# Attention masks added by TensorE in one head group, a later load of one tile's rows, and one reordered product in a hybrid decoder layer

**Profiler page.** One profiled execution on the slowest core, in us unless ns is written; L12 is line 12 of the kernel. 1 busy time (PEld: TensorE's weight loads), 2 busy tenths in 40 slices (PEclk: granted clock), 3 DMA queues, 4 the chain that ended last, 5 costly groups with the idle time before them and its releaser, 6 DMA issues.

```text
span 1619.8 us, 29044 instructions; the slowest of 8 cores (1610.3 to 1619.8 us)
## 1 busy us (share of the span) xinstructions
PE 1486.3 (92%) x8416; PEld 766.6 (47%) x8416; DVE 763.9 (47%) x1252; ACT 660.3 (41%) x2064; POOL 805.3 (50%) x814
## 2 busy tenths in 40 slices
PE   3989999979999899988789999999999999999997
PEld 1445555546665455544334444444444444444443
DVE  2635666557777677888632322330320411403553
ACT  3835555545555566666522222243013022032222
POOL 3736666657677677877622112136126044064443
PEclk9999999989999999999999999999999999999999
DMA  6970111491111723546682102078330333001221
GB/s 161 227 171 24 37 51 49 63 146 45 49 47 44 145 81 98 119 97 129 109 140 79 46 7 66 26 117 131 52 53 1 52 52 50 3 14 24 74 68 72
DMA packets 94056, 122.28 MB, mean 75 GB/s; under 512 B 14032, under 2 KB 73296, under 8 KB 93904
## 3 DMA queue, kind: packets, MB, share of 16 engines
q0 software_dynamic: 45808, 48.93, 20.8%
q1 hardware_dynamic: 48096, 71.50, 14.4%
HBM read 150.19 MB, written 19.14 MB: 105 GB/s over the span
## 4 chain that ended last, share of the span: by engine, by line
PE 77%; DMA 6%; DVE 6%; issue 5%; ACT 3%; POOL 2%; DVEq 0%; SPq 0%; ACTq 0%; POOLq 0%
PE pz L701 45%; PE ps L701 21%; PE pt L706 4%; DMA sb_wb<-w_in 3%; DMA sb_rtb<-rtabs 2%; PE po L701 2%; DVE sb_tB L1321 1%; DVE sb_qkf L1347 1%; PE ps L891 1%; ACT sb_tB L1145 1%; ACT sb_E L1178 1%; PE po L908 1%; DVE sb_mg L1375 0%; DMA scr_att<-sb_ut 0%; ACT sb_kst L1160 0%
## 5 line engine op out<-in xcount | busy, mean ns | idle before, releaser
L701 PE MATMUL pz<-sb_wb,sb_hT_own 128*128 128x512 bf16 x1664 | 394.0, 381 | 0.1
L1494 POOL TENSOR_TENSOR sb_aT<-sb_rl 128x512 bf16<-128x512 f32 x128 | 133.8, 1048 | 244.0 <-ACT sb_rl L1059 243.9
L701 PEld LDWEIGHTS pz<-sb_wb,sb_hT_own 128*128 128x128 bf16 x1664 | 176.9, 113 | 138.7 <-issue 4.8
L1595 POOL TENSOR_TENSOR sb_tA<-sb_tA,sb_tB 128x512 f32<-128x512 f32 x117 | 175.8, 1502 | 124.1 <-DVE sb_tB L1321 112.5
L701 PE MATMUL ps<-sb_wdn,sb_aT 128*128 128x512 bf16 x1024 | 223.9, 379 | 0.0
L701 PE MATMUL pz<-sb_actT,sb_wu 128*128 128x512 bf16 x1024 | 222.0, 379 | 0.0
L1059 ACT ACTIVATE sb_rl<-pz 128x512 f32<-128x512 f32 x128 | 76.4, 597 | 308.5 <-PE pz L701 303.1
L1416 DVE TENSOR_TENSOR sb_x_t<-ps,sb_x_t 128x512 f32<-128x512 f32 x64 | 44.1, 691 | 274.5 <-PE ps L701 274.1
L701 PEld LDWEIGHTS pz<-sb_actT,sb_wu 128*128 128x128 bf16 x1024 | 100.1, 98 | 120.1
L701 PEld LDWEIGHTS ps<-sb_wdn,sb_aT 128*128 128x128 bf16 x1024 | 99.6, 98 | 117.5
L701 PE MATMUL pz<-sb_wb,sb_hT_pre 128*128 128x512 bf16 x464 | 115.0, 393 | 33.7 <-DMA sb_wb<-w_in 20.9
(11 more groups left out here) (200 smaller groups left out, 2305.8 us busy)
## 6 DMA issues: line engine op xcount, KB each, us to landing
sb_wb<-w_in POOLq DMA_DIRECT2D x15, 1024.0 KB, 22.4
sb_tab<-atabs SPq DMA_DIRECT2D x69, 128.0 KB, 2.6
scr_att<-sb_ut SPq DMA_DIRECT2D x32, 264.0 KB, 2.1
sb_xt<-x_pre SPq DMA_DIRECT2D x16, 512.0 KB, 11.4
sb_xt<-x_own SPq DMA_DIRECT2D x16, 512.0 KB, 4.3
sb_wu<-w_up POOLq DMA_DIRECT2D x8, 1024.0 KB, 13.7
sb_wdn<-w_down POOLq DMA_DIRECT2D x8, 1024.0 KB, 19.0
y<-sb_ot SPq DMA_DIRECT2D x16, 512.0 KB, 2.6
```

Of the source, the lines that this page charges most:

```text
L701: ins = pe.matmul(out, l, r, start=(i == 0), stop=(i == n - 1))
L1494: pool.tensor_tensor(out=k.aT[:, j, tg * 512:(tg + 1) * 512], in0=k.rl1[u % 2][:], in1=k.rl1[u % 2][:], op=ALU.mult).then_inc(k.e_aT, 1)
L1595: pool.tensor_tensor(out=k.tA[i % 3][:], in0=k.tA[i % 3][:], in1=k.tB[i % 3][:], op=ALU.add).then_inc(k.b_add, 1)
```

**Old kernel.**

- time, median of 3: 1620.28 us (1620.21 to 1621.04)
- profiled execution: 1620.9 us; span of its slowest core 1619.8 us
- spans of the 8 cores: 1610.3 to 1619.8 us, granted clock 0.987 to 0.989
- TensorE (PE) busy: 1486.3 us, 92%
- VectorE (DVE) busy: 763.9 us, 47%
- ScalarE (ACT) busy: 660.3 us, 41%
- GpSimd (POOL) busy: 805.3 us, 50%
- DMA moved: 122.28 MB, mean 75 GB/s
- chain that ended last: PE 77%, DMA 6%, DVE 6%, issue 5%, ACT 3%, POOL 2%

**Computes.**

```python
s = jnp.einsum('brnqhd,brnkhd->brnhqk', qs, kb).astype(jnp.float32) * (hd ** -0.5)
valid = (dist >= 0) & (dist <= w_sub) & (kpos[:, None, :] >= 0)
s = jnp.where(valid[:, None], s, -jnp.inf)
m = jnp.max(s, axis=-1, keepdims=True)
e = jnp.exp(s - m)
l = jnp.sum(e, axis=-1, keepdims=True)
o = jnp.einsum('brnqhk,brnkhd->brnqhd', (e / l).astype(v.dtype), vb)
...
ret_branch = (jax.nn.silu(rg) * y) @ w_ret_out
gate_r, gate_a = jnp.split(jax.nn.sigmoid(gl + b_gate), N_BRANCH, axis=-1)
x = x + (gate_r * ret_branch + gate_a * att_branch) @ w_o
x = x + jnp.square(jax.nn.relu(rmsnorm(x, g_mlp) @ w_up)) @ w_down
```

**Modification.**

1. In the last head group (i >= 2·NT) the mask is no longer multiplied into E. GpSimd makes once a tile `am` of (mask - 1)·1e30, and TensorE adds it into the scores' bank by a product with the identity ahead of the four score products of each pair of heads; exp then gives zeros. The masking on VectorE and GpSimd is left out for this group, U waits for exp alone, and U, the sums (ut), the division (ob) and its transposes are planned 1.1 us earlier.
2. SyncE waits for K's weights before it issues the third tile's rows; it works in order, so everything behind that issue comes later too. The loads of the other retention weights are issued one tile later.
3. Retention's product of gate chunk 0 stands in front of that chunk's gate projections.

```diff
-                        ev += [(s, "S", q), (s + 0.5, "ex", q), (s + 1.8, "mk", q), (s + 4.5, "U", q), (s + 5.1, "ut", q)]
+                        ev += [(s, "S", q), (s + 0.5, "ex", q), (s + (4.5 if g else 3.4), "U", q), (s + (5.1 if g else 4.0), "ut", q)]
+                        if g:
+                            ev += [(s + 1.8, "mk", q)]
+                        if q == 2 * NT - 3:
+                            ev += [(s + 3.0, "am", 0)]
...
                         if g == 0:
-                            ev += [(s - (14.0 if j == 0 else 7.5), "mg_in", j), (s + 5.6, "ob", j), (s + 9.5, "ob_tr", j), (s + 9.9, "ob_cp", j)]
+                            ev += [(s - (14.0 if j == 0 else 7.5), "mg_in", j), (s + 4.5, "ob", j), (s + 8.4, "ob_tr", j), (s + 8.8, "ob_cp", j)]
...
     for c in range(32):
+        if c == 0:
+            add("rz", 0, 1.8)
         if not (c % 8 == 1):
-            ev.append((at + (7.7 if c == 0 else 1.8), "sg", c))
+            ev.append((at + (5.9 if c == 0 else 1.8), "sg", c))
             add("gz", c, 3.6)
         if c == 0:
-            add("rz", 0, 4.4)
+            at += 2.6
         elif c % 8 == 0:
...
+        self.at -= 1024
+        self.am = tile("am", [128, 512], BF16)
...
             for pr in range(2):
                 if i >= 1:
                     pe.wait_ge(k.b_E, 2 * (i - 1) + pr + 1)
+                added = i >= 2 * NT
+                if added:
+
+                    if i == 2 * NT:
+                        pe.wait_ge(k.c_am, 2)
+                    am = k.am[:, 256:512] if i == 2 * NT else k.am[:, 0:256]
+                    pe.matmul(k.ps[pr][:], k.ident[:], am.unsqueeze(1).to_broadcast([128, 2, 256]), start=True, stop=False)
                 for hh in range(2):
                     h = 2 * pr + hh
                     for kk in range(2):
                         c0 = (hh * 2 + kk) * 128
                         ins = pe.matmul(k.ps[pr][:, c0:c0 + 128], k.kst[(m - 1 + kk) % KR][:, h * 128:(h + 1) * 128],
-                                        k.qT[i % 3][:, h * 128:(h + 1) * 128], start=True, stop=True)
+                                        k.qT[i % 3][:, h * 128:(h + 1) * 128], start=not added, stop=not added or c0 == 384)
...
-                pe.wait_ge((k.b_P0, k.b_P1)[pr], i + 1)
+                if i < 2 * NT:
+                    pe.wait_ge((k.b_P0, k.b_P1)[pr], i + 1)
+                else:
+                    pe.wait_ge(k.b_E, 2 * i + pr + 1)
...
-            if T == 4:
+            if T == 5:
                 load(k.Wv0[:], colw(k.w_in, 1024, 512), k.w_rv[0])
-            if T == 7:
+            if T == 8:
                 load(k.Wv1[:], colw(k.w_in, 1536, 512), k.w_rv[1])
-            if T == 2:
+            if T == 3:
                 load(k.Wq[:], colw(k.w_in, 0, 512), k.w_rq)
-            if T == 10:
+            if T == 11:
                 load(k.Wg0[:], colw(k.w_in, 2048, 512), k.w_rg[0])
-            if T == 13:
+            if T == 14:
                 load(k.Wg1[:], colw(k.w_in, 2560, 512), k.w_rg[1])
                 load(k.msk[:], k.mask01[:, :], k.c_pool)
                 load(k.mskf[:], k.maskf[:, :], k.c_pool)
...
+        if what == "am":
+
+            pool.wait_ge(k.c_pool, 32)
+            for w, mask in enumerate((k.msk, k.mskf)):
+                pool.tensor_scalar(out=k.am[:, w * 256:(w + 1) * 256], in0=mask[:], scalar1=-1.0, scalar2=1e30,
+                                   op0=ALU.add, op1=ALU.mult).then_inc(k.c_am, 1)
...
         if what == "x_in":
+            if T == 2:
+
+                sp.wait_ge(k.w_rk, 16)
             load_rows(T)
```

More of the change, by code:

```diff
@@ L538, in sems @@
         self.c_gain = s("c_gain")
+        self.c_am = s("c_am")
         self.c_bg = s("c_bg")
```

**After the run.** New time over old: 0.9897, so faster.

| | before | changed |
|---|---|---|
| time | 1620.57 us, median (1620.21 to 1621.04) | 1603.43 and 1604.45 us |
| ratio | | 0.9897, 95% interval 0.9873 to 0.9921 |
| slowest core of the profiled execution | core 0, 1619.8 us | core 5, 1603.4 us |
| mean of the 8 cores' spans | 1615.5 us | 1593.4 us |

The change makes the kernel faster by 1.0%, 16.6 us. So in the profiled execution the cores gained 22.1 us in the mean, the slowest 16.4.

What follows compares the result with a forecast made beforehand. TensorE was taken to pace nearly all work between the three places, VectorE to limit the last attention group. Group 11, start 4 and seam 2 us sum to 17 off 1620.3: 1603.5 us, range 1594 to 1613.

Steps and rivals of the forecast that it cites:

- VectorE is the limit here: Last attention group: VectorE, busy 35.36 of 40 us against TensorE's 32.65, was said to be the limit.
- no longer stand right before the copy that S needs: Last attention group: U, the sums and the division, placed earlier, no longer directly precede that copy; no separate size given.
- The step's size: Last attention group: a step was to fall from 8.92 to 8.2 us, 0.7 saved in 16 steps.
- TensorE becomes the limit: Last attention group: TensorE's work rises from 7.3 to at most 7.9 us a step, VectorE's falls from 7.9 to 6.8.
- The group's term: Last attention group: the shorter steps were to take off 11 us.
- The start: Kernel start: K's weights land sooner because only two tiles' rows go ahead of them; 4 us stay.
- up to 9: Kernel start: K's weights, which TensorE awaited until 25.86 us, should land up to 9 us sooner.
- most is given back: Kernel start: third tile's rows and first rotation tables come late, transfers bind again from 55 us; 4 us stay.
- The seam: Between attention and gates: retention's eight products, about 1.8 us, fill part of TensorE's 3.23 us idle; 2 us off.
- The risk named: Last attention group: identity products lengthen 16 steps by 0.59 us, start gives back all; about 1628 us; slower 0.04.

**Why the prediction held, and where its reasons did not.**

The prediction was 1603.5 us, the measurement 1603.43 and 1604.45 us. The total was met (its terms, 11 + 4 + 2, make 1603.3); the terms under it were less good, and one reason was wrong.

**The main cause.** The mask work moved to TensorE and, with it, U (the product of E with V), the sums, the division and its transposes placed earlier, took 15 us off when put in alone (ratio 0.9908). A step of the last head group fell from 8.65 to 8.00 us. Neither half does this alone. With only the earlier places the kernel took 3.8 us less: U then waits 0.63 us for GpSimd's mask product, and VectorE is busy 37.54 of 40 us. With only the masks on TensorE it gained nothing: 2.0 us more, with a step of 8.81 us. The 15 us are far more than the two halves' sum, -3.8 + 2.0 = -1.8 us. The places open the ring of waits that set the step, and taking the masks away removes the wait and the load that stood right behind the ring.

**"VectorE is the limit here": wrong as the first cause.** It was read from 35.36 busy us in 40. With the masks off VectorE and the old places kept, VectorE was busy 25.78 of 40 us and the step did not get shorter. What ended the step was a ring through the fixed order of three engines: copy of q, S (the scores), transpose and ScalarE's copy of k, transposes of the divided result, the projection of Q, U, sums, division, copy of q. Between S and the copy of k it runs through ScalarE's exp and squares in the kernel before, and through the projection of V on TensorE once the identity products stand ahead of S. The prediction named part of it, that U and the sums "no longer stand right before the copy that S needs", but gave it no price. It has one: with U in front of the projection of Q and the masks on TensorE, the step was 8.39 us; with the transposes moved too, 8.00.

**What the load did cost.** No mask product lies on the ring, but the load was not free. In five of twelve steps before, GpSimd's product for the rotation of q, which follows its mask product, started 0.03 to 0.1 us ahead of VectorE's division; the division then took 1.2 us instead of 0.69 and the step 8.92 instead of 8.38. With the masks off both engines and the old places kept this never happens, which is worth about 0.22 us a step (an estimate, 0.54 x 5/12), less than the 0.43 us of the identity products. The busy share of VectorE also holds such longer instructions: it fell by 9.6 us in the window of 40, and the mask products, 1.07 us in each of some 4.6 steps, are 4.9 of that.

**The step's size: met by two errors that cancel.** The prediction took 8.92 us for a step before and 8.2 after. The steps before are 8.4 or 8.9 us, 8.65 in the mean; those after 7.97 to 8.00. The difference, 0.7 us in 16 steps, was nearly right. The identity products were put at no more than 0.59 us a step and cost 0.43, twice the 0.21 us by which one delays the scores behind it. "TensorE becomes the limit" held nearly: it is busy 37.52 of 40 us, and in each step waits 0.50 us for ScalarE's copy of the transposed result.

**The group's term: 11 us forecast, 15 measured.** Between first and last S the masks' part took off 10.7 us in the mean of the cores, as forecast. Missing was the end of the group: behind the last S the kernel was 2.9 us shorter, and the places alone already make 2.2 us of that (806.8 to 804.6). What waits less there was not taken apart.

**The start: 4 us forecast; 5.1 alone, and in the whole change 6.9 in the mean of the cores, 1.2 on the core that ended last.** The third tile's rows now wait until K's weights have landed. These came 8.3 us sooner ("up to 9"). How much stays goes with when the first rotation tables land, and this differs between cores. VectorE's timeline on core 5, the slowest, and on core 1, 14.2 us faster at the end:

```profile
26.06 0.69 DVE L1261 TENSOR_TENSOR sb_rtA<-pz,sb_rtb 128x512 f32<-128x512 f32 x1 [11.79 <-DMA sb_rtb<-rtabs]
```

```profile
20.59 0.69 DVE L1261 TENSOR_TENSOR sb_rtA<-pz,sb_rtb 128x512 f32<-128x512 f32 x1 [6.62 <-DMA sb_rtb<-rtabs]
```

The first table is used 5.5 us later on core 5. All cores fall in line: the four on which this instruction starts at 20.6 to 21.5 us reach the first S at 337.5 to 344.9 us, the four on which it starts at 25.0 to 26.1 at 350.3 to 354.7. TensorE's timeline on core 5:

```profile
27.49 3.57 PE L710 MATMUL pz<-sb_wb,sb_hT_pre 128*128 128x512 bf16 x8 [5.52 <-DVE sb_rtB L1262]
...
33.27 3.27 PE L710 MATMUL pz<-sb_wb,sb_hT_pre 128*128 128x512 bf16 x8 [1.35 <-ACT sb_hT_pre L1100]
...
87.92 3.25 PE L710 MATMUL pz<-sb_wb,sb_hT_pre 128*128 128x512 bf16 x8 [6.86 <-DVE sb_rtB L1262]
```

The last line waits for another table. Until the first S TensorE waits 27.8 us in all for K's weights and for VectorE's products with the tables on core 5, 17.8 on core 1. On core 5 the third tile's K product starts at 33.27 us, on core 1 at 27.37; before, on the slowest core, it started at 34.78. So of the 8.3 us only 1.5 are left on core 5 at the third tile. That most is given back was forecast. That it is given back unevenly was not: the slowest core gained 5.7 us less than the mean of the cores (16.4 against 22.1), and the stretch up to the first S makes 5.7 of that; behind it 1.5 us more and 1.7 us less cancel.

**The seam: 2 us forecast.** Retention's product put ahead of the first gate products took off 3.3 us by the profile when put in alone, 4.6 to 5.2 by the times of two executions. The prediction missed that the gate products behind the wait ran slowly: twelve took 4.30 us before and 2.75 once the wait had shrunk from 3.23 to 0.48 us. Inside the whole change 1.6 us were left of it: with the seam and the start added to the masks' part, 5.1 us come off between first and last S and 3.5 come on behind it. Of the 3.5, 1.7 are a longer wait of TensorE for the load of attention's stored results (0.3 to 2.0 us in the mean of the cores).

**The risk named.** The identity products lengthening the ring was the strongest way to a slower kernel. It is real: with the old places the step grew from 8.65 to 8.81 us and the kernel by 2.0 us. It needs the old order, and the change did not keep it.

So the right total had luck in it. Put in alone, the parts take off 15, 5.1 and about 5 us, which makes 25 and not 17. In the mean of the cores the whole change took off 22.1 us. The measured time shows 16.6 of that, as the core that ended last got 3 us less from the start than forecast and lost 2.2 us behind the last S.

**What to carry to other kernels.**

A busy share of 88% doesn't by itself make an engine the limit: follow the chain of waits once round a step, and if it returns to the same instruction one step later, price what lies on that ring. A reordering and a relief of load may each bring little or cost time, and together bring 15 us, so try them together before giving up either. Where the slowest of several cores sets the time, look at their spread, since a saving in a stage that waits for transfers reaches them unequally.

**What the runs showed of the hardware.**

The division that writes ob, on VectorE, takes 694 ns in the median before and 1234 ns in the changed kernel, with the same operands; before, five in twelve regular steps are at 1.2 us too. The two timelines of the changed kernel, VectorE and GpSimd, show what is beside it:

```profile
735.46 1.23 DVE L1402 TENSOR_TENSOR sb_ob<-sb_mg,sb_rl 128x512 bf16<-128x512 f32 x1 [0.17 <-DVE sb_rl L1398]
```

```profile
735.42 0.72 POOL L1611 TENSOR_TENSOR sb_cg<-sb_tab,sb_qgs 128x256 f32<-128x256 f32 x1
```

GpSimd's product starts 0.04 us before it and takes 0.72 us, and VectorE's instruction is 0.54 us longer than alone. The rotation products beside it, which read one operand from PSUM, stay at 0.68 us. The Trainium skill, "SBUF — State Buffer", section "Who interferes with whom", states that a VectorE instruction with two SBUF inputs contends with a GpSimd instruction that reads SBUF, and calls the port pair that they share an exclusive lock; these numbers agree that the two contend. VectorE's instruction is longer by 0.54 us, which is less than the 0.68 us for which GpSimd's product still runs. In the kernel before, where the division lies on the ring of waits, the steps with such a division are longer by the same 0.54 us (8.92 against 8.38). What it costs the changed kernel was not tried.

TensorE's granted clock was low behind two of its waits at the seam. The kernel before, core 0, waited 3.23, 1.41, 2.15 and 3.16 us there, between short pieces of work:

```profile
800.00:816.00 16.00, 9.24 (x60) 4.77 (x60) 5.66 (x10) 4.71 (x8) 3.87 (x3) 0.83 1.14 177
802.00:804.00 2.00, 2.00 (x7) 0.69 (x6) 0.00 (x0) 0.00 (x0) 0.25 (x1) 0.54 1.12 152
804.00:806.00 2.00, 2.00 (x15) 1.06 (x14) 0.00 (x0) 0.00 (x0) 0.00 (x0) 1.00 0.95 168
818.00:820.00 2.00, 2.00 (x7) 0.60 (x5) 0.00 (x0) 0.00 (x0) 0.00 (x0) 0.50 0.11 24
```

The mean of 0.83 is a mixture of the two levels, 1.2 and 2.4 GHz: 0.54 and 0.50 are about the lower one, behind the waits of 3.23 and 3.16 us, and between them it is 1.00 in spite of the waits of 1.41 and 2.15. At the start of the changed kernel a group of eight products takes 3.57 us behind waits of 6.94 and 5.52 us, and 1.89 us later on. The granted clock is 0.50 from 27 to 31 us, in the second of these groups, but reads 1.00 from 17 to 21 us, in the first, which was as slow; why, the trace doesn't show.
